# The order of a full and two light experts in the last group of a mixture-of-experts layer

**Profiler page.** How to read it: one execution, slowest core, us unless ns; L and a number is a source line. 1 busy time by engine, 2 the same in 40 slices (tenths; PEclk the granted TensorE clock), 3 DMA queues, 4 the chain that set the end, 5 groups by cost and what they waited for, 6 DMA issues and landing times.

```text
span 2464.8 us, 57159 instructions
## 1 busy us (share of the span) xinstructions
PE 2233.3 (91%) x26022; PEld 1430.8 (58%) x26022; DVE 759.5 (31%) x1354; ACT 627.7 (25%) x944; POOL 586.6 (24%) x386
## 2 busy tenths in 40 slices
PE   4999798797999999969869877999999999999995
PEld 2677577565787777848747667444444444343352
DVE  2227766634222222261585653100000000000002
ACT  1243554423222222232646542000000000000002
POOL 5233443241343343423454322000000000000000
PEclk9999899998999999989989988999999999999997
DMA  7543001226534435313100125999999999999993
GB/s 259 195 158 109 6 4 37 87 77 215 179 135 171 154 129 178 102 52 129 43 6 4 37 71 223 385 397 398 404 398 403 398 401 404 383 397 408 408 396 115
DMA packets 192781, 521.16 MB, mean 211 GB/s; under 512 B 7312, under 2 KB 82208, under 8 KB 186912
## 3 DMA queue, kind: packets, MB, share of 16 engines
q1 hardware_dynamic: 182288, 485.38, 52.5%
q10 hardware_dynamic: 9104, 27.97, 3.4%
q0 software_dynamic: 1152, 4.19, 0.5%
HBM read 496.15 MB, written 21.36 MB: 210 GB/s over the span
## 4 chain that ended last, share of the span: by engine, by line
PE 44%; issue 38%; DVE 9%; ACT 4%; DMA 2%; POOL 1%; ACTq 0%; POOLq 0%; DVEq 0%; SPq 0%
PE bank L325 9%; PE bank L327 9%; PE bank L326 9%; PE bank L2003 2%; PE bank L1999 2%; PE bank L2014 2%; PE bank L1880 1%; POOL w_lo L315 1%; PE bank L1976 1%; DVE arena L1541 1%; PE bank L1867 1%; PE bank L1896 1%; PE bank L1900 1%; DVE arena L1769 1%; ACT w_hi L309 1%
## 5 line engine op out<-in xcount | busy, mean ns | idle before, releaser
L315 POOL TENSOR_TENSOR w_lo<-arena,w_hi 128x2048 fp32r<-128x2048 f32 x78 | 354.3, 4543 | 623.5 <-ACT w_hi L309 623.5
L857 PE MATMUL bank<-arena 128*32 128x512 f32 (+1 forms) x3680 | 445.4, 556 | 0.6 <-ACT arena L609 0.6
L325 PE MATMUL bank<-h_hi,w_hi 128*128 128x512 f32 (+1 forms) x1008 | 391.5, 388 | 48.7 <-DVE h_lo L1486 42.6
L326 PE MATMUL bank<-h_lo,w_hi 128*128 128x512 f32 (+1 forms) x1008 | 375.9, 373 | 0.0
L327 PE MATMUL bank<-h_hi,w_lo 128*128 128x512 f32 (+1 forms) x1008 | 375.7, 373 | 0.0
L860 PE MATMUL bank<-arena 128*32 128x256 f32 (+1 forms) x3680 | 265.8, 360 | 0.0
L325 PEld LDWEIGHTS bank<-h_hi,w_hi 128*128 128x128 f32 x1008 | 193.8, 192 | 114.4 <-issue 62.4
L860 PEld LDWEIGHTS bank<-arena 128*32 128x32 f32 x3680 | 119.6, 110 | 241.0 <-issue 227.4
L931 PE MATMUL bank<-arena 128*32 128x512 f32 (+1 forms) x2208 | 221.3, 558 | 10.4 <-DMA arena<-in_moe_w_dram 4.7
L326 PEld LDWEIGHTS bank<-h_lo,w_hi 128*128 128x128 f32 x1008 | 194.7, 193 | 35.2 <-issue 5.2
L593 POOL DMA_INDIRECT arena<-slot_y,arena x4 | 3.8, 950 | 880.4 <-ACTq L683 879.5
(11 more groups left out here) (286 smaller groups left out, 2807.8 us busy)
## 6 DMA issues: line engine op xcount, KB each, us to landing
arena<-in_moe_w_dram SPq DMA_DIRECT2D x168, 2048.0 KB, 12.7
arena<-in_w_mod_dram SPq DMA_DIRECT2D x48, 1024.0 KB, 5.0
arena<-in_ffn_w_dram SPq DMA_DIRECT2D x42, 1024.0 KB, 7.1
arena<-in_w_in_dram SPq DMA_DIRECT2D x26, 1024.0 KB, 6.5
arena<-in_w_out_dram SPq DMA_DIRECT2D x8, 1024.0 KB, 9.6
slot_x<-arena ACTq DMA_DIRECT2D x1, 5376.0 KB, 28.2
slot_y<-arena ACTq DMA_DIRECT2D x1, 5376.0 KB, 57.1
x_store<-arena ACTq DMA_DIRECT2D x2, 2048.0 KB, 6.5
```

Source lines behind the costliest of these rows:

```text
L315: pool.tensor_tensor(lo, slot_view(splits[i][0]), hi, ALU.subtract).then_inc(sem("w_lo"), 1)
L325: nc.tensor.matmul(out_, ah, bh, start=(first and i == 0), stop=False)
L326: nc.tensor.matmul(out_, ah, bl, start=False, stop=False)
L857: mm(bank[b][64 * h + 32 * c:64 * h + 32 * c + 32, 0:n // 2], xa[:, 32 * c:32 * c + 32], w[:, n // 2 * h:n // 2 * (h + 1)], start=first, s ...
```

**Old kernel.**

- time, median of 3 runs: 2465.11 us (2463.06 to 2473.86)
- profiled execution, its own time: 2466.55 us
- span of the profile: 2464.8 us
- granted TensorE clock, mean of the span: 0.959
- TensorE busy: 2233.3 us (91%)
- VectorE busy: 759.5 us (31%)
- ScalarE busy: 627.7 us (25%)
- GpSimd busy: 586.6 us (24%)
- read from and written to HBM: 210 GB/s over the span

**Reference program.**

```python
def swiglu(x, w1, w3, w2):
    return (jax.nn.silu(x @ w1) * (x @ w3)) @ w2

def moe_ffn(x, w_router, b_router, w1, w3, w2):
    logits = (x @ w_router + b_router).astype(jnp.float32)
    top_v, top_i = lax.top_k(logits, TOP_K)
    top_w = jax.nn.softmax(top_v, axis=-1)
    gate = jnp.sum(jax.nn.one_hot(top_i, N_EXPERTS, dtype=jnp.float32) * top_w[..., None], axis=-2).astype(x.dtype)
    out = gate[..., 0:1] * swiglu(x, w1[0], w3[0], w2[0])
    for e in range(1, N_EXPERTS):
        out = out + gate[..., e:e + 1] * swiglu(x, w1[e], w3[e], w2[e])
    return out
```

**Modification.** In each round of w1 and w3 the units go in the order B, C, A, where they went A, B, C, both in the list from which the transfers are issued and in TensorE's loop. The order of ScalarE's and VectorE's work on them, and that of the w2 units, is as before.

```diff
@@ -463,7 +463,7 @@
                     trio_order += [(who,) + u for u in units_of(kind, s_)]
                 elif s_ < NC and who == "A":
                     for u in units_of(kind, s_):
-                        trio_order += [(x_,) + u for x_ in "ABC"]
+                        trio_order += [(x_,) + u for x_ in "BCA"]
         trio_place = {u: j for j, u in enumerate(trio_order)}
 
         def trio_units(x, kind, s):
@@ -999,7 +999,7 @@
                         down_trio(i, "C", s - 1)
                     for kind in ("w1", "w3"):
                         for part in range(len(units_of(kind, s))):
-                            for x in "ABC":
+                            for x in "BCA":
                                 hidden_trio(i, x, kind, s, part)
                     turn_trio(i, "A", s)
                     if s == 0:
```

**Effect.** The kernel now needs 0.75% more time.

| | before | after |
|---|---|---|
| time, median (lowest to highest) | 2467.12 us (2463.06 to 2473.86), 4 runs | 2487.88 us (2485.46 to 2491.08), 4 runs |
| span of the profile | 2464.8 us | 2485.9 us |
| last group, from its first matmul to its last | 314.1 us | 334.9 us |

The changed kernel is slower, by three quarters of a per cent: the ratio to the kernel before is 1.0075, with a 95% interval of 1.0061 to 1.0088, where 2482 us (+17) was forecast. The group of three experts grew by 20.8 us, the span by 21.1: the whole loss lies there. (The length of the group is read from the timelines: 2105.49 to 2419.54 us before, 2105.89 to 2440.79 us after.)

The account below looks back on a forecast made before the run. Transfers and TensorE were both taken to bound the last group, with new TensorE waits reaching the end: 19.9 us of waits plus about 2 of hand-offs, less about 5 for weights, +17 us, 2482 us, between 2470 and 2492.

Parts of the forecast that it names:

- That TensorE, not the transfers, sets the pace: Last group of experts: TensorE busy 17 to 20 us of each 20, so its new waits reach the end, less weight slack.
- The rival of the forecast: Transfers are the real limit, stalls fall where weights were late anyway, only the last chunk's 3 us shows: 2468 us; same 0.24.
- The size of the waits: TensorE waits 3.9 us before w3, 2.0 in the last chunk; 1.76 before the full expert's transposes, last about 0.9; sum 19.9 us.
- The 2 us of hand-offs: Estimated addition of about 2 us to the 19.9 us of TensorE's waits in the last group, making 22 us.
- About 5 us come back from waits for weights: In the last group, a later TensorE no longer waits for weights, which gives back about 5 us.
- The ring carries the six light units: Seven weight buffers should carry six light units in a row, because three full ones, over 10 us each, come ahead.
- the 17 us of the forecast: Net loss forecast in the last group: 22 us of waits and hand-offs, less about 5 us for weights.

**Why the forecast of a slower kernel came true, and where its sum was off.**

**Main cause.** The new order took away the cover of ScalarE's sigmoid and VectorE's products, and TensorE, which sets the pace in the last group of experts, waits for them: 20.9 us in eight places, 14.2 us ahead of w3's first light unit and 6.7 us ahead of the transposes, none of which the kernel before had. TensorE's clock falls behind the three long ones. With the last round of w1 and of w3 put back to A, B, C, so that light units follow the full expert's last unit again, the kernel took 2469.66 us, ratio 1.0005 (0.9988 to 1.0021), where the change as a whole has 1.0075.

**Point by point.**

- *That TensorE, not the transfers, sets the pace.* Right. The transfers ran at 407 to 410 GB/s before in 11 of the 14 stretches of 20 us between 2120 and 2400 us, and seemed a limit as good. With the transfers of the two light experts halved, the kernel before went from 2468.47 to 2460.84 us, no more, and the changed one stayed at 2486.49 us. The rival of the forecast, stalls that vanish in waits for late weights (2468 us), is out.
- *The size of the waits.* 3.9 us ahead of w3 in a wide chunk and about 2.0 us in the narrow one were forecast; 3.95 to 4.03 and 2.22 us came. Ahead of the transposes 1.76 and 0.9 us were forecast; 1.87 to 1.88 and 1.08 us came. The sum of these terms was 19.9 us, and 20.9 us came. The 2 us of hand-offs on top, which made it 22, came from no row of the kernel before; what the runs show in their place is that 1.0 us and 0.7 us more of waits put down to issue.
- *About 5 us come back from waits for weights.* Right: 4.7 us of such waits before, none after.
- *The ring carries the six light units.* Right in the changed kernel: the transfers slackened to 214 GB/s over 20 us while three full units held their buffers, but no unit waited for its weights.
- *Left out: the clock.* Behind each of the three waits of 4 us two light units took 5.35 us, not 3.64, at a granted clock of 0.58 to 0.75 over the first 2.5 us: 3 x 1.71 = 5.1 us that the forecast did not have. The kernel before had one such fall, behind a 3.1 us wait for weights (the full expert's w3 unit of the narrow chunk took 11.89 us where it takes 10.54 in the changed kernel, which has no such fall there): 1.35 us back.

Put together: 20.9 of waits, 0.7 more of waits put down to issue, less 4.7 for weights, plus 5.1 and less 1.35 for the clock, is 20.7 us; the group grew by 20.8 us. Without the clock the same terms give 16.9 us, the 17 us of the forecast; the clock's 5.1 - 1.35 = 3.75 us are the part that it lacked.

**What one wait is worth when it is removed alone.** With the light experts put ahead on ScalarE and VectorE in the changed kernel, the 14.2 us ahead of w3 went, and the 5.1 us of slower light units with them, but the group shortened by only 8.5 us: 5.5 us of waits for weights came back, and the clock fell in another place, at the waits around the transposes (w2's two full units 23.29 us there and 20.81 us elsewhere). (By the ratios to the kernel before, 1.0075 and 1.0057, the kernel gained some 4 us.) With the transfers of the light experts halved on top, the waits for weights went and two such falls were seen. So the parts don't add up one by one: a wait removed uncovers the next limit, which lay within some 7 us.

**Left open.** Why in those two kernels the clock fell around the transposes, between waits of 1.97 and 1.54 us, in three chunks of six and not in the others was not settled; in the changed kernel it fell in none of three, with waits of 1.88 and 1.54 to 1.59 us. No run tried the waits ahead of the transposes alone. Each timeline is of one execution, so how often the clock falls there is not known.

**What to carry to other kernels.**

In an engine's fixed order, what stands between a result's last input and its first user is its cover: before turning an order round, add up the chain (sigmoid, product, and whatever is ahead in the helpers' own order) and the work that is left between. When two limits lie within a few microseconds of each other, halve the load of one to see which binds, and expect only a part of a removed wait back. Price a wait of TensorE with the slower matmuls behind it: here 4 us of idle time cost 5.7.

**What the runs showed of the hardware that was not expected.**

The clock fell behind the waits of 4.0 us (to 0.58, 0.66 and 0.75 over the next 2.5 us) and behind one of 3.1 us in the kernel before (0.62 over 3.7 us). It did not fall in the changed kernel behind the wait of 2.2 us, where the narrow light units took 3.70 us, as before (3.68), nor behind the waits of 1.88 us ahead of the transposes, which took the usual 1.53 us, though a second wait of 1.54 to 1.59 us followed them. With the light experts ahead on ScalarE and VectorE the first of these waits was 1.96 to 1.97 us: there the clock fell to 0.50 in one chunk of three, and with halved transfers in two of three, and it had begun to fall in the transposes ahead of the second wait (0.82 to 0.92 over them).

The kernel before, its unit behind the 3.1 us wait for weights, and the window behind that wait:

```profile
2387.36 11.89 PE L931 MATMUL bank<-arena 128*32 128x256 f32 x192 [3.09 <-DMA arena<-in_moe_w_dram]
2387.30:2391.00 3.70, 3.64 (x44) 2.10 (x48) 0.00 (x0) 0.00 (x0) 0.00 (x0) 0.62 1.06 390
```
